# Spreading the pooling products over the attention steps, and folding the pooling weights into the output weights

### Which function is being tuned?

```python
def _pool_mixer(p, w_pool, pool_scale):
    ...
    total = cs[:, end, grp] - cs[:, start, grp]          # windows of 2, 4, 8, 16 positions
    mean = total / (end - start)
    d = mean - pf
    y = jnp.einsum('btgc,gcd->btgd', d, w_pool).reshape(B, T, POOL_W)
    return y * pool_scale

def _trunk_layer(x, ...):
    h = x * (1.0 + sc1) + sh1
    q, k, v, p = _project(h, w_in)
    attn = attend(q, k, v)
    pool = _pool_mixer(p, w_pool, pool_scale)
    mix = jnp.concatenate([attn, pool], axis=-1) @ w_out
    x = _layer_norm(DEEPNORM_ALPHA * x + g1 * mix, ln1_g, ln1_b)
    ...   # convolutional feed-forward, second layer norm
```

### What was edited?

The 96 matmuls of the pooling products are dealt out one by one over steps 1 to 37, two or three in each, between the scores and the values; a product's copy comes in the step of its eighth matmul. The window sums follow these steps (those of the last group run in steps 36 to 45, before in 27 to 36). The pooling map is no longer applied to the tokens: GpSimd scales the pooling weights (now loaded transposed, in f32) at step 30, TensorE multiplies them into the lower half of the output weights at steps 38, 40, 42 and 44 (8 matmuls of 128x512 a layer), ScalarE copies each pair over the weights in the ring (4 copies of 128x1024), and the output projection reads the differences `dT` themselves. The 12 map matmuls and their 12 scaled evictions are gone, and with them VectorE's wait for the map before it writes the next difference.

```diff
@@ -77,9 +77,14 @@
 STEPS = NU + LAG + 3
 
 
-PP_STEPS = (1, 4, 6, 8, 10, 12, 14, 17, 19, 22, 24, 29)
-PP_AT = {n: (i // 3, 'SSP'[i % 3], i % 3 % 2) for i, n in enumerate(PP_STEPS)}
-SUM_AT, PM_AT = {}, {}
+PP_UNITS = [(g, 'SSP'[i], i % 2) for g in range(4) for i in range(3)]
+PP_PROD_AT, PP_AT = {}, {}
+for i in range(96):
+    PP_PROD_AT.setdefault(1 + i * 5 // 13, []).append((i // 8, i % 8))
+    PP_AT[1 + i * 5 // 13] = PP_UNITS[i // 8] if i % 8 == 7 else PP_AT.get(1 + i * 5 // 13)
+PP_AT = {n: u for n, u in PP_AT.items() if u is not None}
+assert len(PP_AT) == 12
+SUM_AT = {}
 t = 0
 for g in range(4):
     for sg in 'SP':
...
@@ -87,7 +92,7 @@
         for i in range(g + 2):
             SUM_AT[t] = (g, sg, i)
             t += 1
-        PM_AT[t + 2] = (g, sg)
+FOLD_AT = {38 + 2 * i: (i // 2, i % 2) for i in range(4)}
 MOD0_AT = {3 + 4 * i: 4 + i for i in range(8)}
 
 
...
@@ -337,9 +342,9 @@
 
             def layer_loads(l):
 
-                if l > 1:
-                    e.wait_ge(S['pmap'].sem, S['pmap'].at((l - 2, 3, 'P')))
-                e.dma_start(out=wpool[l % 2][:].rearrange("p a b -> p (a b)"), in_=w_pool[l]).then_inc(S['wpld'].sem, S['wpld'].did(l, 16))
+                if l > 0:
+                    e.wait_ge(S['wps'].sem, S['wps'].at((l - 1, 3)))
+                e.dma_start(out=wpool[:].rearrange("p a b -> p (a b)"), in_=w_pool[l]).then_inc(S['wpld'].sem, S['wpld'].did(l, 16))
                 if l > 0:
                     e.wait_ge(S['pv'].sem, S['pv'].at((l - 1, NU - 1)))
                 else:
...
@@ -365,6 +370,13 @@
 
             def masks(l):
                 for n, (qb, kb, m, first, last) in enumerate(AUNITS):
+                    if n == 30:
+                        e.wait_ge(S['wpld'].sem, S['wpld'].at(l))
+                        if l > 0:
+                            e.wait_ge(S['fold'].sem, S['fold'].at((l - 1, 1, 1)))
+                        for g in range(4):
+                            col = V_PSC + l * 4 + g
+                            e.tensor_scalar(out=wps[:, g, :], in0=wpool[:, g, :], scalar1=vecs[:, col:col + 1], scalar2=None, op0=ALU.mult).then_inc(S['wps'].sem, S['wps'].did((l, g)))
                     if m is not None:
                         sign = 1 if m == 'lo' else -1
                         pt = PT[n % 4].rearrange("p (a b) -> p a b", a=8)
...
@@ -585,15 +597,28 @@
 
             def stage_b(l):
                 wp = v3(ring[rings.of(('p', l))[0]], 8)
-                spare = 0
+                busy = 7
                 for n in range(STEPS if l == 0 else NU + LAG):
                     if n < NU:
                         score(l, n)
+                    for u, k in PP_PROD_AT.get(n, ()):
+                        g, sg, h = PP_UNITS[u]
+                        if k == 0:
+                            weights(('p', l))
+                            busy = 13 - busy
+                            claim(('pp', l, g, sg, h), [busy])
+                        c0 = SEG[sg][0] + 512 * h
+                        ins = e.matmul(ps[:, busy, :], wp[:, k, g * 128:(g + 1) * 128], hT[:, k, c0:c0 + 512], start=k == 0, stop=k == 7)
+                        if k == 7:
+                            ins.then_inc(S['pp'].sem, S['pp'].did((l, g, sg, h)))
+                            if u == 11:
+                                rings.ended(('p', l), ('pp', (l, g, sg, h)))
+                                passed[('p', l)] = (l, 0, n)
                     if 0 <= n - LAG < NU:
                         values(l, n - LAG)
                     if l == 0 and n in TURN_AT:
                         qb = TURN_AT[n]
-                        bk, spare = 6 + spare, 1 - spare
+                        bk = 13 - busy
                         claim(('turn', l, qb), [bk])
                         e.wait_ge(S['normd'].sem, S['normd'].at((l, qb)))
                         if n == min(TURN_AT) and l == 0:
...
@@ -601,29 +626,16 @@
                         for c in range(4):
                             ins = e.matmul(ps[:, bk, c * 128:(c + 1) * 128], o_tok[qb % 4][:, c * 128:(c + 1) * 128], identb[:], start=c == 0, stop=c == 3, skip_group_check=True)
                         ins.then_inc(S['turn'].sem, S['turn'].did((l, qb)))
-                    if n in PP_AT:
-                        g, sg, h = PP_AT[n]
-                        bk, spare = 6 + spare, 1 - spare
-                        weights(('p', l))
-                        claim(('pp', l, g, sg, h), [bk])
-                        c0 = SEG[sg][0] + 512 * h
-                        for k in range(8):
-                            ins = e.matmul(ps[:, bk, :], wp[:, k, g * 128:(g + 1) * 128], hT[:, k, c0:c0 + 512], start=k == 0, stop=k == 7)
-                        ins.then_inc(S['pp'].sem, S['pp'].did((l, g, sg, h)))
-                        if n == max(PP_AT):
-                            rings.ended(('p', l), ('pp', (l, g, sg, h)))
-                            passed[('p', l)] = (l, 0, n)
-                    if n in PM_AT:
-                        g, sg = PM_AT[n]
-                        e.wait_ge(S['wpld'].sem, S['wpld'].at(l))
-                        for h in range(SEG[sg][1] // 512):
-                            bk, spare = 6 + spare, 1 - spare
-                            claim(('pm', l, g, sg, h), [bk])
-                            e.wait_ge(S['dT'].sem, S['dT'].at((l, g, sg)))
-                            e.matmul(ps[:, bk, :], wpool[l % 2][:, g, :], dTt[sg][:, h * 512:(h + 1) * 512], start=True, stop=True).then_inc(S['pmap'].sem, S['pmap'].did((l, g, sg, h)))
-                        S['pmap'].table[(l, g, sg)] = S['pmap'].n
+                    if n in FOLD_AT:
+                        i, pair = FOLD_AT[n]
+                        wo = v3(weights(('out', l, i)), 8)
+                        claim(('fold', l, i, pair), [6, 7])
+                        for g in (2 * pair, 2 * pair + 1):
+                            e.wait_ge(S['wps'].sem, S['wps'].at((l, g)))
+                            ins = e.matmul(ps[:, 6 + g % 2, :], wps[:, g, :], wo[:, 4 + g, :], start=True, stop=True)
+                        ins.then_inc(S['fold'].sem, S['fold'].did((l, i, pair)))
                     if l == 0 and n in MOD0_AT:
-                        bk, spare = 6 + spare, 1 - spare
+                        bk = 13 - busy
                         mod_piece(0, MOD0_AT[n], (0, 0, n), bk)
 
             def sums(l, which, p):
...
@@ -657,14 +669,15 @@
                         else:
                             for i in range(4):
                                 e.wait_ge(S['landed%d' % i].sem, S['landed%d' % i].at((l, 4 * tb + i)))
-                        e.wait_ge(S['poolT'].sem, S['poolT'].at((l, 3, 'P' if tb == 0 else 'S')))
+                        e.wait_ge(S['dT'].sem, S['dT'].at((l, 3, 'P' if tb == 0 else 'S')))
+                        e.wait_ge(S['folded'].sem, S['folded'].at((l, 1, 1)))
                     elif dc == 0:
                         e.wait_ge(S['gated'].sem, S['gated'].at((l, 21, 'P' if tb == 0 else 'S')))
                     claim(('prod', l, which, tb, dc), [bk])
                     w = ws[dc // 4]
                     for k in range(8):
                         if which == 1:
-                            rhs = qT[:, k, c0:c0 + 512] if k < 4 else poolT[:, k - 4, c0:c0 + 512]
+                            rhs = qT[:, k, c0:c0 + 512] if k < 4 else dT[:, k - 4, c0:c0 + 512]
                         else:
                             rhs = mT[:, k, c0:c0 + 512]
                         ins = e.matmul(ps[:, bk, :], w[:, k, (dc % 4) * 128:(dc % 4 + 1) * 128], rhs, start=k == 0, stop=k == 7)
...
@@ -819,14 +832,12 @@
                         e.wait_ge(S['pp'].sem, S['pp'].at((l, g, sg, h)))
                         e.copy(dst, ps[:, bk, :].rearrange("p (a b) -> p a b", a=nseq)).then_inc(S['p32'].sem, S['p32'].did((l, g, sg, h)))
                         banks.ended(('pp', l, g, sg, h), ('p32', (l, g, sg, h)))
-                    if n in PM_AT:
-                        g, sg = PM_AT[n]
-                        psc = V_PSC + l * 4 + g
-                        for h in range(SEG[sg][1] // 512):
-                            c0 = SEG[sg][0] + 512 * h
-                            e.wait_ge(S['pmap'].sem, S['pmap'].at((l, g, sg, h)))
-                            e.activation(poolT[:, g, c0:c0 + 512], ps[:, bank(('pm', l, g, sg, h))[0], :], AF.Identity, scale=vecs[:, psc:psc + 1]).then_inc(S['poolT'].sem, S['poolT'].did((l, g, sg)))
-                            banks.ended(('pm', l, g, sg, h), ('poolT', (l, g, sg)))
+                    if n in FOLD_AT:
+                        i, pair = FOLD_AT[n]
+                        wo = ring[rings.of(('out', l, i))[0]]
+                        e.wait_ge(S['fold'].sem, S['fold'].at((l, i, pair)))
+                        e.copy(wo[:, (4 + 2 * pair) * 512:(6 + 2 * pair) * 512], flat(3)).then_inc(S['folded'].sem, S['folded'].did((l, i, pair)))
```

(17 more changed lines are left out.)

### What does the profiler show before the change?

One profiled execution on the slowest core, in us unless ns is written; L12 is line 12 of the kernel. 1 busy time (PEld: TensorE's weight loads), 2 busy tenths in 40 slices (PEclk: granted clock), 3 DMA queues, 4 the chain that ended last, 5 costly groups with the idle time before them and its releaser, 6 DMA issues.

```text
span 2176.6 us, 35163 instructions; the slowest of 8 cores (2167.7 to 2176.6 us)
## 1 busy us (share of the span) xinstructions
PE 2026.0 (93%) x12112; PEld 966.0 (44%) x12112; DVE 1416.7 (65%) x1723; ACT 1096.2 (50%) x1389; POOL 816.1 (37%) x741
## 2 busy tenths in 40 slices
PE   1889999999998999999999899999999899999997
PEld 0454444444444444444444444444444444444443
DVE  0475877247786787626777588743768758772677
ACT  1574744024578565304477675420447857540346
POOL 2132454114363355402454345520335435540233
PEclk9899999999999999999999999999999999999998
DMA  9891265636262045644614124464523412323303
GB/s 196 159 155 32 39 98 94 103 65 109 37 100 40 3 78 93 109 80 80 105 28 80 35 40 76 84 122 78 89 57 55 69 21 40 56 50 60 58 1 116
DMA packets 53180, 162.86 MB, mean 75 GB/s; under 512 B 25360, under 2 KB 30608, under 8 KB 38160
## 3 DMA queue, kind: packets, MB, share of 16 engines
q0 software_dynamic: 25040, 145.80, 39.1%
q1 hardware_dynamic: 27968, 14.82, 2.9%
HBM read 286.98 MB, written 8.39 MB: 136 GB/s over the span
## 4 chain that ended last, share of the span: by engine, by line
PE 72%; DVE 10%; issue 7%; ACT 6%; DMA 3%; POOL 2%; DVEq 0%; ACTq 0%; POOLq 0%
PE ps L499 41%; PE ps L689 11%; PE ps L670 10%; PE ps L563 2%; PE ps L611 2%; DMA ring<-w_q 2%; DVE xT L1087 2%; DVE U L1147 1%; ACT hT L868 1%; DVE xT L1105 1%; PE ps L582 1%; DMA ring<-w_dna 1%; DVE U L994 1%; PE ps L638 1%; PE ps L490 1%
## 5 line engine op out<-in xcount | busy, mean ns | idle before, releaser
L499 PE MATMUL ps<-hT,ring 128*128 128x512 bf16 x3168 | 700.7, 380 | 13.4 <-ACT hT L750 8.0
L904 ACT ACTIVATE U<-ps,vecs 128x1024 f32<-128x1024 f32 (+1 forms) x352 | 338.1, 988 | 713.7 <-PE ps L689 426.1
L384 POOL TENSOR_TENSOR U<-U 128x1024 bf16<-128x1024 f32 (+1 forms) x176 | 319.6, 1816 | 545.9 <-ACT U L909 545.3
L1147 DVE SCALAR_TENSOR_TENSOR U<-ps,vecs,U 128x1023 f32<-128x1023 f32 (+1 forms) x352 | 356.3, 1012 | 194.4 <-ACT U L904 194.3
L499 PEld LDWEIGHTS ps<-hT,ring 128*128 128x128 bf16 x3168 | 309.2, 98 | 389.4 <-issue 21.5
L1149 DVE SCALAR_TENSOR_TENSOR U<-ps,vecs,U 128x1023 f32<-128x1023 f32 (+1 forms) x352 | 357.5, 1016 | 37.4 <-DVE U L1147 0.9
L670 PE MATMUL ps<-U,ring 128*128 128x512 bf16 x1536 | 361.9, 380 | 1.3 <-issue 1.3
L689 PE MATMUL ps<-hT,ring 128*128 128x512 bf16 x1408 | 316.2, 379 | 6.2 <-DVE U L1149 3.5
L499 PE MATMUL ps<-U,ring 128*128 128x512 bf16 x1344 | 291.2, 379 | 1.8 <-DMA ring<-w_dna 1.8
L670 PEld LDWEIGHTS ps<-U,ring 128*128 128x128 bf16 x1536 | 150.3, 98 | 180.2 <-issue 4.1
L400 POOL TENSOR_TENSOR U<-xT 128x512 bf16<-128x512 f32 x96 | 122.1, 1273 | 255.2 <-DVE xT L1087 255.1
(11 more groups left out here) (92 smaller groups left out, 1584.1 us busy)
## 6 DMA issues: line engine op xcount, KB each, us to landing
ring<-w_mod POOLq DMA_DIRECT2D x48, 1024.0 KB, 10.4
ring<-w_up POOLq DMA_DIRECT2D x44, 1024.0 KB, 14.1
ring<-w_dna POOLq DMA_DIRECT2D x16, 896.0 KB, 9.9
ring<-w_out POOLq DMA_DIRECT2D x8, 1024.0 KB, 11.6
ring<-w_dnb POOLq DMA_DIRECT2D x8, 1024.0 KB, 10.2
y<-xT SPq DMA_DIRECT2D x24, 256.0 KB, 2.1
ring<-w_q POOLq DMA_DIRECT2D x4, 1024.0 KB, 11.0
xT<-x_in POOLq DMA_DIRECT2D x8, 512.0 KB, 36.6
```

Source lines behind the costliest of these rows:

```text
L384: e.tensor_tensor(out=mT[:, j % HALF, c0:c0 + n], in0=a_buf[:, 0:n], in1=g_buf[:, 0:n], op=ALU.mult).then_inc(S['gated'].sem, S['gated'].d ...
L499: ins = e.matmul(ps[:, 2 * s + h, :], lhs(k), rhs(k, c0 + h * 512, c0 + (h + 1) * 512), start=k == 0, stop=k == k_n - 1)
L904: e.activation(buf[:, 0:w], src, AF.Identity, bias=vecs[:, cbc + ch:cbc + ch + 1], scale=vecs[:, cwc + ch:cwc + ch + 1]).then_inc(S['ida'] ...
L1147: e.scalar_tensor_tensor(out=tv[:, :, 1:L], in0=sv[:, :, 0:L - 1], scalar=vecs[:, c_0:c_0 + 1], in1=tv[:, :, 1:L], op0=ALU.mult, op1=ALU.a ...
```

### How fast was the old version?

| | before |
|---|---|
| time, median of 3 runs | 2288.6 us (2176.15 to 2479.25) |
| profiled execution, time | 2179.07 us |
| its span, slowest core | 2176.6 us |
| TensorE (PE) busy | 2026.0 us, 93% |
| VectorE (DVE) busy | 1416.7 us, 65% |
| ScalarE (ACT) busy | 1096.2 us, 50% |
| GpSimd (POOL) busy | 816.1 us, 37% |
| chain that ended last | PE 72%, DVE 10%, issue 7%, ACT 6% |

### What was predicted before the run?

No engine full; three in-order queues waiting for each other set the pace. Relief of at most 14 us a layer, less 7 on VectorE, was put at 6.5, 26 in four layers: from 2179 to 2153 us, range 2125 to 2180.

### Did it help?

New time over old: 1.0132, so slower.

The change made the kernel slower: ratio 1.0132 (95% interval 1.0106 to 1.0157); the median of all six executions is 2214.6 us, of before 2177.95. The profiled execution took 2196.19 us, that of before 2179.07.

What follows compares the result with a forecast made beforehand.

Steps and rivals of the forecast that it cites:

- the change acts in the attention stages and nowhere else: Attention stage of each layer: the change acts there, about 73 us of the span, four times over.
- ScalarE would stop waiting for whole pooling products: Attention stage: the 9.0 us ScalarE waited ahead of the 12 product copies should mostly go.
- the sum of relief: ScalarE in each attention stage: evictions 8.0, their wait 1.1 and product wait 9.0, less copies 4.1: at most 14 us.
- about half would come back on VectorE, 7 us a layer: End of each attention stage: the last two groups' window sums move later and give back 7 us a layer.
- The strongest way to the other side: VectorE falls behind, the last pooled difference follows the attention, output projection starts about 4 us later a layer: 2195 us.
- four copies in place of twelve evictions are a saving: ScalarE in each layer: 12 scaled map evictions (8.0 us, 1.1 us waited) go, four copies of 4.1 us come.
- GpSimd's four multiplications hide in its idle time: GpSimd in each layer: its four small multiplications of the pooling weights should hide in its idle time.

### Why was the prediction wrong?

It forecast 2153 us, faster by 26, with a range of 2125 to 2180; the kernel became slower by about 20 (2176.6 to 2196.9). In what follows the fold is all that multiplies the pooling weights into the output weights, and the spread is the dealing out of the pooling products' matmuls over the steps, by which VectorE's window sums come later too. Later layers are the second to the fourth; steps are counted from the first exponential of a layer. Step by step:

**That the change acts in the attention stages and nowhere else was right.** They took 290.4 us in all four layers before and 307.7 after, 17.3 of the 18.0 us by which the profiled span grew.

**That ScalarE would stop waiting for whole pooling products was right, that this was worth time was not.** In the third layer its wait ahead of the product copies went from 9.0 to 0.2 us, and its wait ahead of the exponentials from 2.8 to 16.1. The step that failed is the sum of relief, "at most 14 us a layer": it added up waits and work of ScalarE as if they were time of the stage. In the later layers the first 30 steps gained 4.7 us (50.0 to 45.3), and the steps behind them lost more. How little the relief is worth was measured with the products whole as before and the fold made cheap (its scalings moved to four steps without a mask, its copies cut to 8 columns): that kernel has 48 evictions and 48 map matmuls less than before, and it took 2175.3 us, 0.9989 (0.9978 to 1.0000) of the time before. Its trace says why: VectorE has window sums and normalisations in one queue, and a normalisation that TensorE needs stands behind sums. TensorE and ScalarE ran ahead by about 4 us and then waited 3.85 and 4.28 us until VectorE, busy for 24.9 of the 27.6 us up to its last difference, reached a normalisation; the last difference came 58.0 us after the first exponential, before 59.3. That VectorE sets this pace is read from the waits: no run made VectorE's own work less, so what that would bring is open. Nor was the fold wholly free in that kernel, as VectorE's same instructions took 52.4 us a layer instead of 51.0.

**That about half would come back on VectorE, 7 us a layer, was right in kind and about right in size.** In the later layers the last pooled difference came 72.4 us after the first exponential instead of 59.3, and in the second layer the output projection followed it by 0.36 us. VectorE was busy 27 of 46 us in the first 30 steps, before 39 of 50, and made up for it in the last steps. From step 30 to the output projection the later layers took 26.7 us instead of 20.0, and still 26.1 with the scalings moved apart and the copies narrowed, so about 6 us of the give-back need neither. (The sum itself slipped: 14 less 7 is 7 us a layer and 28 in all, not 6.5 and 26.) The strongest way to the other side that the prediction named, a last difference ready only after the attention and an output projection 4 us later in each layer, is what the trace shows; that its 2195 us lies so near to 2196.9 is in part luck, as the stages grew by 8.9 us in the first layer and 2.8 in the others, and the copies and the scalings had their share.

**That four copies in place of twelve evictions are a saving was wrong in its place.** The count of busy time was right (8.0 to 4.1 us). But what ScalarE gained by the missing evictions ended in its wait for VectorE, and the copies lie in steps 38 to 44, where the exponentials had followed each other at 1.03 us. With whole products and the scalings apart, the copies cost 8.2 us of time (2183.5 with them, 2175.3 with them 8 columns wide).

**That GpSimd's four multiplications hide in its idle time was wrong.** Made in one block they hold GpSimd for 4.94 to 5.28 us ahead of masks that TensorE waits for (2.84 us for one of them, in the fold with whole products). Moved to four steps without a mask they gave back 6.0 us with whole products (2189.5 to 2183.5) and 3.6 in the changed kernel. In the changed kernel one of them took 0.60 us beside a VectorE copy out of PSUM, and 1.245 on average in the third layer's block, beside VectorE's sums and differences. The Trainium skill, page "SBUF — State Buffer", section "SBUF: two separate sides", says that GpSimd and VectorE share a port pair as an exclusive lock for a whole instruction, which VectorE takes also with two operands in SBUF against a GpSimd operation that reads SBUF. The trace agrees: in the second layer the block's second scaling began at 693.02 us, 0.03 us behind a VectorE difference with two such operands, which ended at 694.26, and took 1.63 us, until 694.65.

**The first layer was not looked at by itself.** It also makes transpositions and modulation pieces in the two banks of the products, and it lost 8.9 us, half of the whole loss. With the fold alone it took 80.7 us, as before (80.5); with the products spread on top 89.4. Whole products at the same late steps gave 84.9, so by this order 4.2 us go with the later steps and 4.5 with the spread itself. The 4.5 fit TensorE's waits for the two banks (6.8 us against 1.8), which is read and not shown. The 4.2 do not come back by ending the spread at step 29: with the scalings apart and the copies narrowed too, the first layer then took 89.5 us.

**The main cause, in one sum.** The relief bought almost no time, and what the change adds and moves cost 21.6 us. What it takes away, with the fold made cheap beside it, brought 1.3 us (2176.6 to 2175.3), by the trace because TensorE and ScalarE waited for VectorE; what it adds stood in the way: the copies 8.2 us, the block of scalings 6.0, and the spread with its later window sums 7.4 (2189.5 to 2196.9), by this order all of it in the first layer, because in the three others the late steps cost 5.0 us each and the spread gave 5.5 back. 2175.3 + 8.2 + 6.0 + 7.4 = 2196.9. The sum goes by this order, for these costs overlap in the last steps. With the scalings apart and the copies narrowed, the spread costs 18.6 us (2175.3 to 2193.9, one execution), 11.8 of them in the first layer and 1.2 in each of the others. From the changed kernel the copies alone bring nothing when narrowed (2201.1), while VectorE's late sums hold the end beside them, and neither moving the scalings and narrowing the copies together (2193.9) nor also ending the spread at step 29 (2191.4) brings back the time of before.

### What carries over to other kernels?

Before you add up what an engine is spared, find out which queue the others wait for, and look at its busy time stretch by stretch: VectorE was the least busy of the three in the stage, and yet TensorE and ScalarE, once relieved, waited for it, because the short operation that TensorE needs stood in one queue with long ones. Work that is moved later ends later: ask what the last instruction of each engine in the stage is, and put new work where its engine waits, not where it is full. When two engines hold the same end, taking away one of them can show nothing, as when the copies alone were narrowed in the changed kernel (2201.1 us against 2196.9); test each with the other one gone.

### What did the runs show of the hardware that I had not expected?

A VectorE operation on a few columns can take as long as a GpSimd instruction beside it still lasts. GpSimd's and VectorE's order of time in the changed kernel, second layer (start us, us, instruction):

```profile
691.45 4.94 POOL L379 TENSOR_SCALAR wps<-wpool,vecs 128x128 bf16<-128x128 f32 x4
...
708.33 2.03 POOL L384 TENSOR_SCALAR_AFFINE_SELECT U<-U 128x1024 bf16<-128x1024 bf16 x1 [3.10 <-ACT U L820]
```

```profile
699.59 0.16 DVE L1009 TENSOR_TENSOR U<-U,ecfs 128x8 f32<-128x8 f32 x1
...
709.51 0.86 DVE L1009 TENSOR_TENSOR U<-U,ecfs 128x8 f32<-128x8 f32 x1
```

The edge correction of 128x8 took 0.16 us at 699.59 and 0.86 at 709.51; the second ended at 710.37, and GpSimd's mask at 708.33 + 2.03 = 710.36. In the traces of all ten kernels 645 of 4480 such edge corrections took over 0.4 us, and every one of the 645 ended within 0.04 us of the end of a GpSimd instruction. So work that is put on GpSimd is not free for VectorE beside it.

TensorE's clock can fall to the lower of its two levels (1.2 GHz) in a wait for VectorE: in the last layer of the kernel with whole products, scalings apart and narrow copies, the wait of 3.85 us is followed by three pairs of score matmuls at 1.04 us instead of 0.59, and the granted clock from step 35 to the output projection is 0.82. So that wait for VectorE cost more than it lasted. The Trainium skill, page "TensorE: Matmul & The Clock Gate", section "What's actually happening", says the same of the direction: throttled is the default, and activity releases the throttle.
